# A fourth pair of split buffers in the expert stage, and expert weights read in pairs of adjacent rows

## The chip, the core and the metric

The kernel runs on one NeuronCore of one Trainium2 chip. The metric is the device time of one execution in microseconds (us), as the median of several runs. The engines are TensorE (PE; its weight loads are listed as PEld), VectorE (DVE), ScalarE (ACT), GpSimd (POOL) and SyncE (SP), which here only issues DMAs. They run beside each other and wait for each other by semaphores.

## The reference, cut to what matters

Two layers of a transformer trunk run over 640 tokens (512 latent, 128 context; width 1024, f32). Each layer has three token mixers behind one input projection, a merge, an output projection, and then a mixture of 16 experts of which each token uses two:

```
lg = t @ w_rg + b_rg;  grp = argmax(lg)                  # one of 4 groups
le = t @ w_re + b_re;  top 2 of the 4 experts of the group, weights top_w
hid = silu(t @ w_eg[e]) * (t @ w_eu[e])                  # 1024 -> 256, twice
y   = sum over the two experts e of gate[e] * (hid @ w_ed[e])   # 256 -> 1024
x   = x + gt2 * y
```

The change is in this expert part only.

## The kernel before

A layer first projects, mixes and merges (some 750 us, PE working almost without a pause); then comes the router, and then the *expert stage*, in which every expert works on a block of up to 128 token rows, gathered by index. The stage is the two stretches of some 190 us around 800 to 1000 and 1785 to 1975 us. `g` counts the rounds of the stage, `turn` counts pairs of experts, and `expert_steps` runs a prologue, two steps written out, a loop over `turn`, and an epilogue, on each engine with its own `prologue`, `step` and `epilogue`.

**Units.** An expert has six weight units of 128x1024 f32 (512 KB): four of gate and up (two chunks of 128 input features each, `q` 0 to 3) and two of down (`q` 4 and 5). SP loads them, two DMAs to a unit, into 12 raw slots (`raw` 0 to 5, `raw_more` 0 to 5), two experts ahead: `load` waits (L736) until DVE has made the low part of the unit that was in the slot.

**Splitting.** PE multiplies f32 numbers as the sum of a rounded high part and a rest, in three passes (hi·hi, hi·lo, lo·hi). ACT makes the high part (`half`, L1194, `w_hi`), DVE the rest (`low`, L1734, `w_lo`); both go into a ring of `SPL` = 3 pairs of buffers, by `j % SPL`. `half` waits until the unit has landed (`s_rawx`) and until PE has used the unit three before it (`r_used`). The semaphore `r_used` starts at `SPL` more than its base, which is what makes it "three before".

**A step of one expert e**, in the order of each engine's own program:

- PE: `gate_up(e)`, 24 matmuls into one PSUM bank (L2280; six to a unit, 512 moving columns: 256 of gate and 256 of up); `turn_rows(e+1)`, 8 transposes of the next expert's gathered rows `xg` (L2271); `down(e-1)`, 12 matmuls (L2297); `turn_hidden(e)`, 2 transposes (L2287).
- ACT: `half` of units 1 and 2; `result(e-2)`, which copies the finished rows to `yo` (L1211) and issues their store (L1213); `half` of units 3 and 4 and of the two down units of expert e-1; `silu(e)` (`hg`, L1203), which waits until PE has used unit 4; `turned_rows(e+1)` (`xT_hi`, L1199), which waits for the transposes.
- DVE: `low` of units 1 and 2; `turned_hidden(e-1)` (`hidT_hi`, `hidT_lo`, L1751, L1753); `low` of the other four; `hidden(e)` (`hid`, L1745), after `silu`; `turned_rows(e+1)` (`xT_lo`, L1739), after ACT's `xT_hi`.
- POOL: the gather of `xg` two experts ahead (L830).

So gate and up of an expert come before down of the expert before it, and each engine keeps this order whatever is ready.

At the end of the first layer's stage the first four units of the next layer (`v`) are split by ACT and DVE as well, three into the ring and the fourth into a pair of its own, `w_v3` (ring place `SPL + 1`), which lies behind the tiles of the expert stage and is idle during the stage.

Of the kernel before, what the change touches and what calls it, by code (L numbers as in the profile page):

```python
# [13 lines left out]
F32 = mybir.dt.float32  # L14
# [104 lines left out]

N_BR = 3  # L120
RAW, SPL = 6, 3
EXU = 12


# [75 lines left out]
def ds(a, n):  # L200
    return bass.ds(a, n)


def build(nc, a, out_yp, out_ys, out_st, out_ck, out_cv):
    with ExitStack() as ctx:
# [283 lines left out]
        w_out_u = a["w_out"].rearrange("l (k p) n -> p (l k) n", p=P)  # L489
        w_ada_u = a["w_ada"].rearrange("l d n -> (l d) n")  # L490
        b_ada_u = a["b_ada"].rearrange("l (b c n) -> l (b c) n", b=ADA_BLOCKS, c=2)
        w_eg_u = a["w_exp_gate"].rearrange("l e (k p) f -> p (l e k) f", p=P)
        w_eu_u = a["w_exp_up"].rearrange("l e (k p) f -> p (l e k) f", p=P)
        w_ed_u = a["w_exp_down"].rearrange("l e (k p) n -> (l e k p) n", p=P)

        def u_cols(u):
# [14 lines left out]

        def lo_of(ring):
            return w_lo[:, ring, :] if ring < SPL else (w_more, w_v3, w_lr)[ring - SPL][:, 1, :]

        def unit_slot(l, u):

# [86 lines left out]
        def _(sp):  # L603
# [83 lines left out]
            for l in range(DEPTH):  # L687
# [36 lines left out]
                with sp.Fori(0, now) as r:  # L724
                    g = (done + r) * ROUND_UNITS

                    sp.wait_ge(r_lo, SET + EXU + g)
                    hold(sp)

                    def load(turn, j, e, q):  # L730


                        sp.wait_ge(r_lo, SET + g + turn * EXU + j + 1)
                        if isinstance(turn, int) and turn == 0 and j < RAW:
                            wait_free(LAST[l][j])
                        dst = raw_slot(j % EXU)  # L736
                        if q < 4:
                            c = (l * NE + e) * KC + 2 * q
                            dst = dst.rearrange("p (k i f) -> p k i f", k=2, i=2)
                            sp.dma_start(dst[:, :, 0, :], w_eg_u[:, ds(c, 2), :]).then_inc(s_rawx[j % EXU], 16)  # L740
                            sp.dma_start(dst[:, :, 1, :], w_eu_u[:, ds(c, 2), :]).then_inc(s_rawx[j % EXU], 16)
                        else:
                            c = (l * NE + e) * 2 + q - 4

                            sp.dma_start(dst[:, 0:512], w_ed_u[ds(c * P, P), 0:512]).then_inc(s_rawx[j % EXU], 16)
                            sp.dma_start(dst[:, 512:], w_ed_u[ds(c * P, P), 512:D]).then_inc(s_rawx[j % EXU], 16)

                    def prologue():
                        for q in range(4):
                            load(0, q, 0, q)  # L750

                    def step(turn, i, first=False, last=False):
                        e = turn * 2 + i
                        for j, q in in_order(i):
                            load(turn, j, e if q < 4 else e - 1, q)

                    def epilogue():
                        for q in (4, 5):
                            load(NE // 2 - 1, 6 + q, NE - 1, q)

                        for j in range(NEXT_V):
                            sp.wait_ge(r_lo, SET + g + NE // 2 * EXU + j + 1)
                            if l + 1 < DEPTH:
                                for kk in range(2):
                                    sp.dma_start(raw[:, j, 512 * kk:512 * kk + 512].rearrange("p (k n) -> p k n", k=1),
                                                 w_in_u[:, ds((l + 1) * KC + 2 * j + kk, 1), C_GV:C_GV + 512]).then_inc(s_rawx[j], 16)
                            else:
                                hold(sp)
                                sp.sem_inc(s_rawx[j], 32)

                    expert_steps(sp, prologue, step, epilogue)
# [11 lines left out]
        def _(pool):  # L783
# [18 lines left out]
            for l in range(DEPTH):  # L802

                if l:
                    before = rounds_before(pool, l)
                    pool.wait_ge(r_used, SET + SPL + before * ROUND_UNITS)
                    hold(pool)
                    pool.sem_inc(s_split, NEXT_V)
                for u in range(NEXT_V if l else 0, UNITS):
# [37 lines left out]
        def _(act):  # L847
# [32 lines left out]
            for l in range(DEPTH):  # L880
# [302 lines left out]
                with act.Fori(0, now) as r:  # L1183
# [5 lines left out]
                    def half(turn, j):  # L1189

                        act.wait_ge(s_rawx[j % EXU], expert_landed(g, turn, j))

                        act.wait_ge(r_used, SET + g * ROUND_UNITS + turn * EXU + j + 1)
                        nc.scalar.copy(w_hi[:, j % SPL, :], raw_slot(j % EXU)).then_inc(r_hi, 1)  # L1194

                    def turned_rows(turn, e):

# [1 line left out]
                        nc.scalar.copy(xT_hi[:, e % 2, :, :], pair(0, 1024).rearrange("p (k n) -> p k n", k=KC)).then_inc(r_Thi, 1)  # L1199

                    def silu(turn, e, used):
                        act.wait_ge(r_used, SET + SPL + g * ROUND_UNITS + turn * EXU + used)
                        A(hg[:, e % 2, :], ps[:, 4 + e % 2, 0:FE], ACT.Silu).then_inc(r_hg, 1)  # L1203

                    def result(turn, e):


                        act.wait_ge(r_used, SET + SPL + g * ROUND_UNITS + turn * EXU + (10 + 6 * e if e < 1 else EXU))

                        act.wait_ge(r_ys[e % 2], SET + (g * (NE // 2) + turn + e // 2) * 16)  # L1210
                        nc.scalar.copy(yo[:, e % 2, :], pair(1, 1024)).then_inc(r_yo, 1)  # L1211
                        act.wait_ge(r_yo, SET + g * NE + turn * 2 + e + 1)
                        act.dma_start(ye_d[ds((turn * 2 + e) * SLOTS, SLOTS), :], yo[:, e % 2, :]).then_inc(r_ys[e % 2], 16)  # L1213
# [20 lines left out]
                    def epilogue():  # L1234
                        for j in (10, 11):
                            half(NE // 2 - 1, j)
                        result(NE // 2 - 1, 0)
                        result(NE // 2 - 1, 1)

                        for j in range(NEXT_V):  # L1240
                            if l + 1 < DEPTH:
                                act.wait_ge(s_rawx[j], expert_landed(g, NE // 2, j))
                                if j < SPL:
                                    act.wait_ge(r_used, SET + g * ROUND_UNITS + NE // 2 * EXU + j + 1)
                                nc.scalar.copy(hi_of(ring_of(j)), raw_slot(j)).then_inc(r_hi, 1)
                        if l + 1 == DEPTH:
                            act.drain()
                            act.sem_inc(r_hi, NEXT_V)
# [15 lines left out]
        def _(dve):  # L1264
# [24 lines left out]
            for l in range(DEPTH):  # L1289
# [407 lines left out]
                with dve.Fori(0, now) as r:  # L1697
# [33 lines left out]

                    def low(turn, j):
                        dve.wait_ge(r_hi, SET + g * ROUND_UNITS + turn * EXU + j + 1)
                        V.tensor_tensor(w_lo[:, j % SPL, :], raw_slot(j % EXU), w_hi[:, j % SPL, :].bitcast(F32), ALU.subtract).then_inc(r_lo, 1)  # L1734

                    def turned_rows(turn, e):
                        dve.drain()
# [70 lines left out]
        @block.tensor  # L1808
        def _(pe):

            pe.sem_inc(r_used, SPL)
            set_semaphores(pe, 4)
            mm = nc.tensor.matmul
            tr = nc.tensor.transpose
# [1 line left out]
            def passes(ring):  # L1816

                return ((hi_of(ring), 0), (hi_of(ring), 1), (lo_of(ring), 0))

            def feature(l, what, n, b, act_pair, nk=KC, m=P, chunk0=0):  # L1820

# [46 lines left out]
            for l in range(DEPTH):  # L1868
# [381 lines left out]
                with pe.Fori(0, now) as r:  # L2250
# [10 lines left out]

                    def unit(turn, j):
                        pe.wait_ge(r_lo, SET + EXU + g * ROUND_UNITS + turn * EXU + j + 1)
                        return passes(j % SPL)

                    def turn_rows(turn, e):

                        pe.wait_ge(r_xg[e % 2], (g * (NE // 2) + turn + e // 2 + 1) * 16)
                        pe.wait_ge(r_Tlo, SET + g * NE + turn * 2 + e)
                        for k in range(KC):  # L2270
                            ins = tr(psf[:, k * P:(k + 1) * P], xg[:, e % 2, k * P:(k + 1) * P], ident)  # L2271
                        ins.then_inc(r_T, 1)

                    def gate_up(turn, e, first):
                        pe.wait_ge(r_Tlo, SET + g * NE + turn * 2 + e + 1)
                        for j in range(4):
                            for kk, ws in enumerate((unit(turn, first + j), passes((first + j) % SPL))):
                                k = 2 * j + kk
                                for q, (w, h) in enumerate(ws):
                                    ins = mm(ps[:, 4 + e % 2, :], (xT_hi, xT_lo)[h][:, e % 2, k, :], w[:, 512 * kk:512 * kk + 512],  # L2280
                                             start=(k == 0 and q == 0), stop=(k == KC - 1 and q == 2))
                            ins.then_inc(r_used, 1)

# [31 lines left out]

                    def epilogue():
                        down(NE // 2 - 1, 1, 10)
                        pe.wait_ge(r_used, SET + SPL + g * ROUND_UNITS + NE // 2 * EXU)
                        pe.wait_ge(r_lo, SET + EXU + (g + 1) * ROUND_UNITS)
                        hold(pe)  # L2320
                        pe.sem_inc(r_used, NEXT_V)
# [25 lines left out]
```

## Time and profile before

| | |
|---|---|
| runs, us | 2020.89, 2012.65, 2019.69; median 2019.69 |
| span of the profiled execution, us | 2015.7 |
| busy in the span: PE, PEld | 1774.4 us (88%), 1546.7 us (77%) |
| DVE, ACT, POOL | 1112.0 (55%), 699.8 (35%), 614.9 us (31%) |
| DMA | 323.94 MB in 301809 packets, mean 161 GB/s |
| mean granted TensorE clock | 0.948 |

The profiled execution is one more run than the three; its own time is its span, 4.0 us under their median. The shares are means over stages with different limits: in the projection stages PE is at work nearly all the time, DMA at a fifth to a half of its time; in the expert stage DVE, ACT and the DMA queues are near their limit as well. What the change is worth is to be read in the expert stage alone, by the wait that ends last there. Idle time of an engine that nobody waits for costs nothing.

### The profile page before, as it was taken

What the parts mean: (1) busy time and instruction counts of PE and PEld (TensorE: products, weight loads), DVE (VectorE), ACT (ScalarE), POOL (GpSimd) and SP (SyncE); (2) the same over time, 40 slices, a digit from 0 to 9 for tenths busy, and PEclk for the clock granted to TensorE, in tenths of its full rate; (3) what the DMA queues carried; (4) which work ended last, traced back from release to release, by engine and by line L of the source; (5) the groups of instructions that cost most, each with busy time, mean ns of one, the idle gap of its engine ahead of it and who ended that gap; (6) DMA issues with size and microseconds to landing.
All of it is one profiled execution on the core that took longest, in us unless ns stands there. A gap on an engine that the chain in (4) does not pass through costs nothing. (4 is left out here: it accounts for less than half of the span.)

```text
span 2015.7 us, 31581 instructions
## 1 busy us (share of the span) xinstructions
PE 1774.4 (88%) x11735; PEld 1546.7 (77%) x11735; DVE 1112.0 (55%) x1607; ACT 699.8 (35%) x1022; POOL 614.9 (31%) x414
## 2 busy tenths in 40 slices
PE   4899999999999995799659999999989999759990
PEld 0799999888898973667449999998879898647770
DVE  2357775555222255788673777655522322678885
ACT  2133332445000002677633333135420000237773
POOL 2443434322354440000114334333224445110001
PEclk8899999999999997899879999999999999869995
DMA  7322221212355566999772222231225556189985
GB/s 279 93 70 67 57 74 50 68 56 67 112 168 170 163 238 230 338 376 375 256 239 67 61 66 59 61 78 51 72 67 178 152 176 221 74 267 376 375 294 187
DMA packets 301809, 323.94 MB, mean 161 GB/s; under 512 B 46392, under 2 KB 244296, under 8 KB 301680
## 3 DMA queue, kind: packets, MB, share of 16 engines
q1 hardware_dynamic: 272992, 242.26, 38.3%
q10 hardware_dynamic: 21200, 52.65, 7.0%
q0 software_dynamic: 7488, 27.27, 3.6%
q8 instruction: 86, 1.41, 0.3%
q14 instruction: 43, 0.35, 0.1%
HBM read 288.22 MB, written 33.90 MB: 160 GB/s over the span
## 5 line engine op out<-in xcount | busy, mean ns | idle before, releaser
L797 POOL CAST w_hi<-raw 128x1024 fp32r<-128x1024 f32 (+1 forms) x173 | 171.6, 992 | 836.4 <-PE ps L1828 506.9
L1828 PE MATMUL ps<-hT_hi,w_hi 128*128 128x320 f32 x1728 | 401.9, 314 | 9.9 <-issue 4.0
L1828 PE MATMUL ps<-hT_hi,w_lo 128*128 128x320 f32 x1728 | 395.6, 310 | 0.0
L1828 PE MATMUL ps<-hT_lo,w_hi 128*128 128x320 f32 x1728 | 395.4, 310 | 0.0
L799 POOL TENSOR_TENSOR w_lo<-raw,w_hi 128x1024 fp32r<-128x1024 f32 (+1 forms) x173 | 375.2, 2169 | 25.6 <-issue 1.1
L1828 PEld LDWEIGHTS ps<-hT_hi,w_hi 128*128 128x128 f32 x1728 | 288.8, 189 | 18.7 <-issue 11.3
L1828 PEld LDWEIGHTS ps<-hT_lo,w_hi 128*128 128x128 f32 x1728 | 291.2, 189 | 0.0
L1828 PEld LDWEIGHTS ps<-hT_hi,w_lo 128*128 128x128 f32 x1728 | 290.7, 189 | 0.0
L830 POOL DMA_INDIRECT xg<-h_scratch,sidx x32 | 31.2, 975 | 398.8 <-PE ps L2271 281.5
L1127 ACT ACTIVATE sg<-ps 128x640 f32<-128x640 f32 x32 | 22.5, 704 | 359.3 <-PE ps L1828 359.3
L2280 PE MATMUL ps<-w_hi,xT_hi 128*128 128x512 f32 x256 | 109.7, 429 | 40.5 <-DVE w_lo L1734 40.5
L1734 DVE TENSOR_TENSOR w_lo<-raw,w_hi 128x1024 fp32r<-128x1024 f32 x96 | 113.1, 1220 | 13.3 <-ACT w_hi L1194 12.3
L1734 DVE TENSOR_TENSOR w_lo<-raw_more,w_hi 128x1024 fp32r<-128x1024 f32 x96 | 113.3, 1220 | 9.7 <-ACT w_hi L1194 9.5
L1194 ACT CAST w_hi<-raw_more 128x1024 fp32r<-128x1024 f32 x96 | 96.9, 1048 | 31.2 <-PE ps L2280 20.8
L1194 ACT CAST w_hi<-raw 128x1024 fp32r<-128x1024 f32 x96 | 96.3, 1049 | 30.5 <-PE ps L2280 20.1
L1497 DVE SCALAR_TENSOR_TENSOR s_sb<-ps,con 128x384 f32<-128x384 f32 (+2 forms) x80 | 40.8, 552 | 113.4 <-PE ps L2075 113.4
L2280 PEld LDWEIGHTS ps<-w_hi,xT_hi 128*128 128x128 f32 x256 | 49.4, 193 | 69.5 <-DVE w_lo L1734 60.9
L2280 PE MATMUL ps<-w_lo,xT_hi 128*128 128x512 f32 x256 | 102.6, 401 | 0.0
L2280 PE MATMUL ps<-w_hi,xT_lo 128*128 128x512 f32 x256 | 102.2, 399 | 0.0
L1567 DVE TENSOR_TENSOR sg<-sg,ps 128x640 f32<-128x640 f32 x16 | 13.1, 822 | 155.9 <-PE ps L1828 155.9
L1828 PE MATMUL ps<-yT_hi,w_hi 128*128 128x320 f32 x384 | 93.0, 323 | 0.0
L1828 PE MATMUL ps<-yT_hi,w_lo 128*128 128x320 f32 x384 | 87.3, 308 | 0.0
(307 smaller groups left out, 3089.8 us busy)
## 6 DMA issues: line engine op xcount, KB each, us to landing
raw<-in_w_in SPq DMA_DIRECT2D x104, 512.0 KB, 4.1
raw<-in_w_ada SPq DMA_DIRECT2D x90, 512.0 KB, 6.6
raw_more<-in_w_exp_down SPq DMA_DIRECT2D x72, 256.0 KB, 6.9
raw<-in_w_exp_gate SPq DMA_DIRECT2D x68, 256.0 KB, 6.0
raw<-in_w_exp_up SPq DMA_DIRECT2D x68, 256.0 KB, 7.7
expert_scratch<-yo ACTq DMA_DIRECT2D x32, 512.0 KB, 6.2
raw_more<-in_w_exp_gate SPq DMA_DIRECT2D x60, 256.0 KB, 6.3
raw_more<-in_w_exp_up SPq DMA_DIRECT2D x60, 256.0 KB, 7.8
```

The lines of the kernel that those rows point to most:

```text
L797: nc.gpsimd.tensor_copy(hi[:, 0:n], raw[:, slot, 0:n])
L799: nc.gpsimd.tensor_tensor(lo[:, 0:n], raw[:, slot, 0:n], hi[:, 0:n].bitcast(F32), ALU.subtract).then_inc(s_split, 1)
L830: nc.gpsimd.indirect_dma_start(out=xg[:, e % 2, :], out_offset=None, in_=h2_d, in_offset=bass.IndirectOffsetOnAxis(ap=sidx[:, e:e + 1].bit ...
L1127: A(in_two(sg[:, i, :]), two(merge_pair(n, 2 * i)), ACT.Sigmoid).then_inc(s_sig, 1)
L1194: nc.scalar.copy(w_hi[:, j % SPL, :], raw_slot(j % EXU)).then_inc(r_hi, 1)
L1497: ins = V.scalar_tensor_tensor(s_sb[:, i, b, lo_:hi_], ps[:, score_bank(i, b), lo_:hi_], float(HD) ** -0.5, strip[:, lo_:hi_], ALU.mult, A ...
L1567: V.tensor_tensor(in_two(sg[:, 1, :]), in_two(sg[:, 1, :]), two(merge_pair(n, 3)), ALU.mult).then_inc(s_zm, 1)
L1734: V.tensor_tensor(w_lo[:, j % SPL, :], raw_slot(j % EXU), w_hi[:, j % SPL, :].bitcast(F32), ALU.subtract).then_inc(r_lo, 1)
L1828: ins = mm(ps[0:m, 2 * b + c, 0:HT], w[:, k * m:(k + 1) * m], act_pair[h][:, chunk0 + k, HT * c:HT * (c + 1)], start=(k == 0 and i == 0), ...
L2280: ins = mm(ps[:, 4 + e % 2, :], (xT_hi, xT_lo)[h][:, e % 2, k, :], w[:, 512 * kk:512 * kk + 512], start=(k == 0 and q == 0), stop=(k == KC ...
```

## The change

The ring of the expert stage gets a fourth pair (`EX_SPL` = 4), which is the idle `w_v3`; `ex_hi`, `ex_lo` and `ex_passes` take the place of `hi_of`, `lo_of` and `passes` there, and all counts of `r_used` start one higher. Gate and up weights are cut otherwise: chunk pair j of 256 input features has feature 2p + i of the pair on partition p, so that a partition reads two rows of 256 f32 that lie one behind the other in memory, 2 KB in one piece instead of two of 1 KB. Each DMA now fills the left (gate) or right (up) half of the slot. Correspondingly the transposes of `xg` take every second column, and a gate/up matmul reads its 512 moving columns as two runs of 256. The down weights are loaded as two halves of 64 partitions with full rows (4 KB a piece) instead of two column halves of 128 partitions (2 KB a piece). The number and the order of the instructions on each engine stay, and so does the number of DMAs.

```diff
 RAW, SPL = 6, 3
+EX_SPL = 4
...
-        w_eg_u = a["w_exp_gate"].rearrange("l e (k p) f -> p (l e k) f", p=P)
-        w_eu_u = a["w_exp_up"].rearrange("l e (k p) f -> p (l e k) f", p=P)
+        w_eg_u = a["w_exp_gate"].rearrange("l e (j p i) f -> p (l e j) (i f)", p=P, i=2)
+        w_eu_u = a["w_exp_up"].rearrange("l e (j p i) f -> p (l e j) (i f)", p=P, i=2)
...
+        def ex_hi(j):
+            return hi_of(j % EX_SPL if j % EX_SPL < SPL else SPL + 1)
+        def ex_lo(j):
+            return lo_of(j % EX_SPL if j % EX_SPL < SPL else SPL + 1)
...
                         if q < 4:
-                            c = (l * NE + e) * KC + 2 * q
-                            dst = dst.rearrange("p (k i f) -> p k i f", k=2, i=2)
-                            sp.dma_start(dst[:, :, 0, :], w_eg_u[:, ds(c, 2), :]).then_inc(s_rawx[j % EXU], 16)
-                            sp.dma_start(dst[:, :, 1, :], w_eu_u[:, ds(c, 2), :]).then_inc(s_rawx[j % EXU], 16)
+                            c = (l * NE + e) * (KC // 2) + q
+                            for i, w_ in enumerate((w_eg_u, w_eu_u)):
+                                sp.dma_start(dst[:, 512 * i:512 * i + 512].rearrange("p (o n) -> p o n", o=1), w_[:, ds(c, 1), :]).then_inc(s_rawx[j % EXU], 16)
                         else:
...
-                            sp.dma_start(dst[:, 0:512], w_ed_u[ds(c * P, P), 0:512]).then_inc(s_rawx[j % EXU], 16)
-                            sp.dma_start(dst[:, 512:], w_ed_u[ds(c * P, P), 512:D]).then_inc(s_rawx[j % EXU], 16)
+                            for i in range(2):
+                                sp.dma_start(dst[i * HD:(i + 1) * HD, :], w_ed_u[ds(c * P + i * HD, HD), :]).then_inc(s_rawx[j % EXU], 16)
...
-                        nc.scalar.copy(w_hi[:, j % SPL, :], raw_slot(j % EXU)).then_inc(r_hi, 1)
+                        nc.scalar.copy(ex_hi(j), raw_slot(j % EXU)).then_inc(r_hi, 1)
...
-                                if j < SPL:
-                                    act.wait_ge(r_used, SET + g * ROUND_UNITS + NE // 2 * EXU + j + 1)
+                                act.wait_ge(r_used, SET + g * ROUND_UNITS + NE // 2 * EXU + j + 1)
...
-                        V.tensor_tensor(w_lo[:, j % SPL, :], raw_slot(j % EXU), w_hi[:, j % SPL, :].bitcast(F32), ALU.subtract).then_inc(r_lo, 1)
+                        V.tensor_tensor(ex_lo(j), raw_slot(j % EXU), ex_hi(j).bitcast(F32), ALU.subtract).then_inc(r_lo, 1)
...
-            pe.sem_inc(r_used, SPL)
+            pe.sem_inc(r_used, EX_SPL)
...
-                            ins = tr(psf[:, k * P:(k + 1) * P], xg[:, e % 2, k * P:(k + 1) * P], ident)
+                            ins = tr(psf[:, k * P:(k + 1) * P], xg[:, e % 2, 2 * P * (k // 2) + k % 2:2 * P * (k // 2 + 1):2], ident)
...
-                                    ins = mm(ps[:, 4 + e % 2, :], (xT_hi, xT_lo)[h][:, e % 2, k, :], w[:, 512 * kk:512 * kk + 512],
+                                    ins = mm(ps[:, 4 + e % 2, :].rearrange("p (i f) -> p i f", i=2), (xT_hi, xT_lo)[h][:, e % 2, k, :],
+                                             w.rearrange("p (i k f) -> p i k f", i=2, k=2)[:, :, kk, :],
```

The other edits put `EX_SPL` where `SPL` stood in waits on `r_used`.

## Rows read from the trace of the kernel before

**Rows 1.** The page's costliest groups: ACT's casts of the expert stage

```profile
L1194 ACT CAST w_hi<-raw_more 128x1024 fp32r<-128x1024 f32 x96 | 96.9, 1048 | 31.2 <-PE ps L2280 20.8
L1194 ACT CAST w_hi<-raw 128x1024 fp32r<-128x1024 f32 x96 | 96.3, 1049 | 30.5 <-PE ps L2280 20.1
```

**Rows 2.** Stretches: us, busy of PE, PEld, DVE, ACT, POOL; clock, DMA share, GB/s

```profile
850.00:900.00 50.00, 45.46 (x214) 35.40 (x213) 43.35 (x46) 37.39 (x41) 3.76 (x4) 1.00 1.07 378
903.51:914.44 10.93, 9.92 (x47) 7.71 (x47) 9.48 (x11) 8.26 (x10) 0.94 (x1) 1.00 1.07 375
```

**Rows 3.** The chain in order of time, one expert: start us, us, what

```profile
1867.87 1.02 ACT yo L1211
...
1869.63 1.06 ACT w_hi L1194
...
1870.71 1.23 DVE w_lo L1734
...
1871.99 3.03 PE ps L2280 x12
1875.02 0.89 PE ps L2271 x8
...
1878.78 1.02 ACT yo L1211
```

**Rows 4.** Waits from 850 to 950: total us, times, longest us

```profile
ACT w_hi L1194 <- PE ps L2280: 9.9, 9, 1.1
ACT w_hi L1194 <- ACT yo L1211: 7.6, 10, 0.8
...
DVE xT_lo L1739 <- ACT xT_hi L1199: 3.9, 9, 0.5
```

**Rows 5.** ACT in order of time: start us, us, what [idle before, releaser]

```profile
893.75 2.96 ACT L1194 CAST w_hi<-raw_more 128x1024 fp32r<-128x1024 f32 x3 [0.74 <-ACT yo L1211]
897.80 1.05 ACT L1194 CAST w_hi<-raw_more 128x1024 fp32r<-128x1024 f32 x1 [1.09 <-PE ps L2280]
899.18 0.38 ACT L1203 ACTIVATE hg<-ps 128x256 f32<-128x256 f32 x1 [0.33 <-PE ps L2280]
900.05 1.02 ACT L1199 CAST xT_hi<-ps 128x1024 fp32r<-128x1024 f32 x1 [0.49 <-PE ps L2271]
```

**Rows 6.** DVE in order of time, the same expert

```profile
894.83 3.50 DVE L1734 TENSOR_TENSOR w_lo<-raw_more,w_hi 128x1024 fp32r<-128x1024 f32 x3
898.88 1.22 DVE L1734 TENSOR_TENSOR w_lo<-raw_more,w_hi 128x1024 fp32r<-128x1024 f32 x1 [0.56 <-ACT w_hi L1194]
...
901.10 1.22 DVE L1739 TENSOR_TENSOR xT_lo<-ps,xT_hi 128x1024 fp32r<-128x1024 f32 x1 [0.41 <-ACT xT_hi L1199]
```

**Rows 7.** Stretches with pieces of 1 KB, 2 KB, 4 KB, 512 B; 512 B to halves

```profile
902.00:903.50 1.50, 1.00 (x6) 0.59 (x4) 1.50 (x3) 1.50 (x3) 0.00 (x0) 1.00 1.11 350
...
976.50:979.50 3.00, 2.87 (x14) 2.11 (x12) 2.45 (x3) 3.00 (x4) 0.00 (x0) 1.00 1.06 388
1010.00:1020.00 10.00, 0.00 (x0) 0.00 (x0) 9.62 (x9) 3.44 (x3) 2.19 (x3) 0.50 1.02 407
562.30:562.70 0.40, 0.40 (x5) 0.40 (x4) 0.00 (x0) 0.00 (x0) 0.00 (x0) 1.00 1.02 301
573.70:573.90 0.20, 0.20 (x3) 0.20 (x2) 0.00 (x0) 0.00 (x0) 0.00 (x0) 1.00 0.98 289
```

**Rows 8.** DMA issues from 970.4 to 970.6: KB each, median us to landing

```profile
raw_more<-in_w_exp_down SPq DMA_DIRECT2D x2, 256.0 KB, 8.4
```

**Rows 9.** ACT in order of time: the last two casts of the first stage

```profile
986.59 2.15 ACT L1194 CAST w_hi<-raw_more 128x1024 fp32r<-128x1024 f32 x2
```

**Rows 10.** Stretches, L2271 alone: us, PE, PEld; clock, DMA share, GB/s

```profile
810.30:812.30 2.00, 1.94 (x8) 1.57 (x8) 0.50 1.10 360
898.90:900.10 1.20, 1.04 (x8) 0.80 (x7) 1.00 1.09 369
```

**Rows 11.** The chain in order of time, a projection stage

```profile
1668.88 10.75 PE ps L1828 x72
```

More of the change, by code:

```diff
@@ L805, in _ @@
                     before = rounds_before(pool, l)
-                    pool.wait_ge(r_used, SET + SPL + before * ROUND_UNITS)
+                    pool.wait_ge(r_used, SET + EX_SPL + before * ROUND_UNITS)
                     hold(pool)
@@ L1201, in silu @@
                     def silu(turn, e, used):
-                        act.wait_ge(r_used, SET + SPL + g * ROUND_UNITS + turn * EXU + used)
+                        act.wait_ge(r_used, SET + EX_SPL + g * ROUND_UNITS + turn * EXU + used)
                         A(hg[:, e % 2, :], ps[:, 4 + e % 2, 0:FE], ACT.Silu).then_inc(r_hg, 1)
                     def result(turn, e):
-                        act.wait_ge(r_used, SET + SPL + g * ROUND_UNITS + turn * EXU + (10 + 6 * e if e < 1 else EXU))
+                        act.wait_ge(r_used, SET + EX_SPL + g * ROUND_UNITS + turn * EXU + (10 + 6 * e if e < 1 else EXU))
                         act.wait_ge(r_ys[e % 2], SET + (g * (NE // 2) + turn + e // 2) * 16)
@@ L1818, in passes, with ex_passes @@
                 return ((hi_of(ring), 0), (hi_of(ring), 1), (lo_of(ring), 0))
+            def ex_passes(j):
+                return ((ex_hi(j), 0), (ex_hi(j), 1), (ex_lo(j), 0))
             def feature(l, what, n, b, act_pair, nk=KC, m=P, chunk0=0):
@@ L2263, in unit @@
                         pe.wait_ge(r_lo, SET + EXU + g * ROUND_UNITS + turn * EXU + j + 1)
-                        return passes(j % SPL)
+                        return ex_passes(j)
                     def turn_rows(turn, e):
@@ L2276, in gate_up @@
                         for j in range(4):
-                            for kk, ws in enumerate((unit(turn, first + j), passes((first + j) % SPL))):
+                            for kk, ws in enumerate((unit(turn, first + j), ex_passes(first + j))):
                                 k = 2 * j + kk
                                 for q, (w, h) in enumerate(ws):
-                                    ins = mm(ps[:, 4 + e % 2, :], (xT_hi, xT_lo)[h][:, e % 2, k, :], w[:, 512 * kk:512 * kk + 512],
+                                    ins = mm(ps[:, 4 + e % 2, :].rearrange("p (i f) -> p i f", i=2), (xT_hi, xT_lo)[h][:, e % 2, k, :],
+                                             w.rearrange("p (i k f) -> p i k f", i=2, k=2)[:, :, kk, :],
                                              start=(k == 0 and q == 0), stop=(k == KC - 1 and q == 2))
@@ L2317, in epilogue @@
                         down(NE // 2 - 1, 1, 10)
-                        pe.wait_ge(r_used, SET + SPL + g * ROUND_UNITS + NE // 2 * EXU)
+                        pe.wait_ge(r_used, SET + EX_SPL + g * ROUND_UNITS + NE // 2 * EXU)
                         pe.wait_ge(r_lo, SET + EXU + (g + 1) * ROUND_UNITS)
```

## The prediction

> **What bounds the kernel now.** I read the page's groups first, for the waits that the change aims at. In the expert stage ACT casts each 128x1024 weight unit (`w_hi`, L1194), DVE subtracts (`w_lo`, L1734) and PE multiplies. Before the casts ACT stood idle 20.8 + 20.1 = 40.9 us in all, most of it until PE had finished with an older unit [rows 1]: this is the three-deep ring, and a fourth pair would take that wait away. Whether it is worth anything must be read from the stage itself.
>
> The stretches come next. In the full part of the stage PE is busy 45.5 of 50 us and DVE 43.4, the DMA engines show a share of 1.07 at 378 GB/s, and one expert lasts 10.93 us [rows 2]. Three things are near their limit, so the reader has to find the one whose wait ends last. The chain in order of time shows it, expert after expert: ACT copies `yo` at 1867.87, casts the third gate/up unit at 1869.63, DVE makes its `w_lo` at 1870.71, PE runs the 12 matmuls of units three and four from 1871.99 and then the 8 transposes of the next expert's rows at 1875.02; ACT casts `xT_hi` and the next two units, and the next `yo` starts at 1878.78, 10.91 us after the first [rows 3]. Every link is program order on an engine, or data that was just made. None is a free split buffer.
>
> The ring's wait lies beside this chain. The sum of waits has it: 9.9 us in 9 waits over 100 us, 1.1 us each [rows 4]. ACT's rows show which unit it is: three casts run in one go at 893.75, and the sixth unit of the step (the second down unit, `d1`) is cast at 897.80 after 1.09 us idle, then `silu` (L1203) waits 0.33 us for PE's last gate/up matmul and `xT_hi` (L1199) 0.49 us for the transposes [rows 5]. On DVE the late cast delays `d1`'s subtraction by 0.56 us, but after `hidden` DVE stands idle again until ACT's `xT_hi` is there, 0.41 us in this expert [rows 6], 0.4 us on average and 9 times in 9 experts [rows 4]. So the delay is swallowed before the chain comes past DVE again.
>
> **The change part by part.** *Fourth pair.* The cast of unit j now waits for unit j-4 instead of j-3. `d1`'s cast then follows its neighbours at once: 893.75 + 2.96 = 896.71 instead of 897.80, ready at 897.8 instead of 898.9. DVE subtracts it from 898.33 (its three subtractions before end there: 894.83 + 3.50 [rows 6]) instead of 898.88. `silu` still waits for PE (899.18), `hidden` still for `silu` (ends 899.56 [rows 5], so `hidden` could end before 900.2), and `xT_lo` still for `xT_hi`, which starts at 900.05 because the transposes end there. `xT_lo` at 901.10 does not move, and with it nothing on the chain. Worth: 0. The stall goes two places: about 1.1 us from before `d1`'s cast to before `silu` (0.33 becomes 1.4 us), and about 0.6 us on DVE from before `w_lo` to before `hidden` and `xT_lo`. At the start of a layer's stage the fourth unit of the first expert is cast earlier too. PE's 24 matmuls of that expert run without a gap today, so this is 0 as well. The fourth of the next layer's `v` units now waits for a free buffer where it did not; it stands in ACT's order behind the last `yo`, which waits for PE's last use already: 0.
>
> *Larger pieces in the loads.* Per expert 2.097 MB of gate and up weights, 1.049 MB of down weights, 0.524 MB of rows in and 0.524 MB of results out: 4.194 MB, at 375 GB/s [rows 2] 11.18 us against a period of 10.93. The queue falls behind by a quarter of a microsecond per expert, and the lead it starts with pays for that: the last two loads, issued near 970.5, land 8.4 us later at 978.9, and the later of their two casts runs at 986.59 + 2.15 - 1.05 = 987.7 [rows 8, 9], 8.8 us later. No cast in the stage waits for a load: the waits of L1194 are for PE and for `yo` alone [rows 4]. After the change gate and up move in pieces of 2 KB instead of 1 KB. A stretch with pieces of 1 KB alone shows 350 GB/s, one with 2 KB alone 388, one with 4 KB alone 407 [rows 7]. So 2.097 MB take 5.40 us instead of 5.99, and 1.049 MB 2.58 instead of 2.70 at pieces of 4 KB: 11.18 - 0.71 = 10.47 us. The DMA engines would no longer be the slowest, yet nothing was waiting for them. Worth now: 0, with 8.8 us of cover, which grows.
>
> *Down weights by halves of 64 partitions.* The nearest rows are the branch weights that are loaded so already: pieces of 512 B to 64 partitions ran at 289 GB/s in the peak stretch, the same size to 128 partitions at 301 [rows 7]. Four per cent apart in so short a stretch is no difference: I take the full rate, 0; the other bound is half the rate, priced under the rivals.
>
> The Trainium skill, "SBUF — State Buffer", section "Door 1: The DMA port swizzle", speaks against this edit: 64 adjacent partitions reach 8 of the 16 ports, measured there at 196 GB/s for 1 MiB. By that figure the down weights would take an estimated 5.4 us per expert instead of 2.70, and the time would come out as in the second case below. The 289 GB/s here do not fit it.
>
> *Transposes with step two.* Since partition p now holds rows 2p and 2p+1, the 8 transposes per expert read every second column of `xg`. No row shows such a read. They lie on the chain, 0.89 us of it [rows 3]. Below: no change. Above: the first eight of the stage, at a granted clock of 0.50 (1.2 GHz), took 1.94 us against 1.04 at 1.00 (2.4 GHz) [rows 10], so a read at half pace would cost 0.90 us per expert, 29 us over 32. The nearest row in kind is the second, the same eight at the same clock, which differs in the step alone: I take 0 and keep 29 for the range.
>
> The Trainium skill, "SBUF — State Buffer", section "Specifications (TRN2)", gives lines of 16 bytes and the full rate from two hits per line, which a step of two in 4-byte numbers still makes; no run here shows it.
>
> *Gate and up matmuls over two runs of 256.* A matmul of 320 columns takes 10.75 / 72 = 0.149 us [rows 11], 0.47 ns per column. Two runs of 256 at that price make 0.239 us, and one of 512 now takes 3.03 / 12 = 0.253 [rows 3]. No room for a cost: 0. The number of instructions on every engine stays.
>
> **Sum.** The profiled execution has a span of 2015.7 us, 4.0 below the median of 2019.69. Five terms of 0 leave 2015.7, and the median where it was: 2019, rounded down.
>
> **The cases.** *1, no change:* as above, 2011 to 2027, which is the spread of the three runs before (2012.65 to 2020.89) and some room for terms of a few microseconds.
>
> *2, the halves load slowly, slower.* Place: the down units in SP's queue. At half of 407 GB/s 1.049 MB take 5.15 us, and an expert's traffic 11.18 - 0.59 - 2.70 + 5.15 = 13.04 us. That is 2.11 us per expert over 10.93, 34 us over 16, of which the twelve raw slots hold two experts, 22 us, ahead. ACT's casts would then wait for loads, 12 us per layer, 24 in all: 2044. It decides from 22/16 = 1.37 us per expert on, a traffic of 12.3 us, where the down weights run at under 239 GB/s. The 289 of the nearest row stand against it; the short stretch that shows them speaks for some doubt.
>
> *3, the transposes pay for the step, slower.* They are on the chain, so each 0.1 us counts 3.2 us: 2048 at half pace, beyond 0.5% from 0.31 us per expert on. Nothing in the profile speaks for or against.
>
> *4, the ring's wait was on the path after all, faster.* DVE's 0.56 us for 30 experts would be 17 us, 2003; all of ACT's 40.9 us, 1979. The chain and DVE's idle time before `xT_lo` speak against it; that all three engines run within 10% of the period speaks for some unseen gain from looser waits.
>
> **How the numbers follow.** Case 1 has 0.68, case 2 0.10, case 3 0.10, case 4 0.12. The predicted time is that of case 1, 2019. The range goes from 2008 to 2036: case 1 whole, the milder half of cases 2 and 3, and little of case 4, about 8 in 10. A measurement of this kernel can tell about 0.5%, 10 us, from no change: faster than that 0.11 (case 4), slower 0.21 (2, 3, and a tail of 1), the same 0.68.
>
> **What would show it.** Right: an expert still lasts 10.9 us; the chain runs through the same links; the wait of `w_hi` on PE is gone from the stage, and the waits of `hg` on PE grow from 0.3 to about 1.4 us each; DVE's idle time before `xT_lo` grows to about 1 us; the DMA share falls below 1 and loads no longer land later from expert to expert. Wrong: a period under 10.6 us (case 4); ACT's casts waiting for a DMA (case 2); eight transposes over 1.04 us (case 3); gate/up matmuls spaced wider than 0.23 us.

## The result, and the profile after

The changed kernel takes 2075.15 us (median of 4 runs, 2067.2 to 2089.59) against 2019.45 for the kernel before on the same chip: a ratio of 1.029, 95% interval 1.026 to 1.031 (the ratios are estimated from the single runs and differ a little from the quotient of the two medians). It is slower by 56 us, outside the range of the prediction. The profiled execution (2089.59, span 2087.8) is the slowest of the four: it is 72 us longer than the profiled execution before, and those 72 us are what the rows below explain.

The start of every `yo` copy measures the two expert stages, on the kernel before and then after (count, ns min/median/max, first and last start in us):

```profile
L1211 ACT COPY yo<-ps x16: 1012/1014/1016, 837.5 to 994.5; 128x1024 f32<-128x1024 f32 x16
L1211 ACT COPY yo<-ps x16: 1012/1013/1016, 1813.4 to 1970.3; 128x1024 f32<-128x1024 f32 x16
```

```profile
L1219 ACT COPY yo<-ps x16: 1006/1011/1017, 837.4 to 1030.0; 128x1024 f32<-128x1024 f32 x16
L1219 ACT COPY yo<-ps x16: 1003/1012/1017, 1851.0 to 2042.2; 128x1024 f32<-128x1024 f32 x16
```

From the first to the last `yo` it was 157.0 and 156.9 us; now it is 192.6 and 191.2. That is 69.9 of the 72.1 us, all inside the expert stages. The page's chain (as shares of the span; `SPq` is SP's queue of DMA issues) and its groups say which wait is new; they answer to [rows 1]. The last line is from the page of the kernel before:

```profile
PE 12%; SPq 5%; DVE 3%; issue 3%; DMA 2%; ACT 1%; DVEq 1%; POOL 0%; POOLq 0%; ACTq 0%
...
L1202 ACT CAST w_hi<-raw 128x1024 fp32r<-128x1024 f32 x80 | 81.8, 1049 | 45.2 <-DMA raw<-in_w_exp_up 28.3
...
L1202 ACT CAST w_hi<-raw_more 128x1024 fp32r<-128x1024 f32 x64 | 66.7, 1049 | 42.3 <-DMA raw_more<-in_w_exp_down 29.3
...
raw<-in_w_exp_up SPq DMA_DIRECT2D x68, 256.0 KB, 16.0
```

```profile
raw<-in_w_exp_up SPq DMA_DIRECT2D x68, 256.0 KB, 7.7
```

The casts now wait for loads, and SP's queue, which issues them, stands on the chain that ended last. A load of `w_exp_up` takes 16.0 us from issue to landing, 7.7 before. The stretches, to be read beside [rows 2], show when it begins (columns as there):

```profile
850.00:900.00 50.00, 45.34 (x207) 35.10 (x206) 41.79 (x45) 35.73 (x39) 3.75 (x4) 1.00 1.04 322
900.00:950.00 50.00, 36.62 (x160) 26.31 (x158) 32.06 (x35) 28.11 (x31) 3.75 (x4) 1.00 1.05 296
950.00:1000.00 50.00, 35.74 (x150) 24.94 (x150) 32.89 (x35) 28.40 (x31) 1.88 (x2) 1.00 1.05 282
```

The DMA share is full in all three, and the engines move 322, 296 and 282 GB/s. In the kernel before the share was full too from 850 to 950 us, at 378 and 374 GB/s; its loads then ended near 979 us. Up to about 895 us PE does not feel the lower rate: twelve raw slots are two experts of lead. Then the lead is gone, and every expert lasts as long as its traffic (4.19 MB at 282 GB/s are 14.9 us): `yo` starts at 905.92, 920.95 and 936.02, 15.05 us apart.

```profile
905.92 1.01 ACT L1219 COPY yo<-ps 128x1024 f32<-128x1024 f32 x1
907.64 1.05 ACT L1202 CAST w_hi<-raw 128x1024 fp32r<-128x1024 f32 x1 [0.71 <-DMA raw<-in_w_exp_up]
...
910.43 1.05 ACT L1202 CAST w_hi<-raw 128x1024 fp32r<-128x1024 f32 x1 [1.74 <-DMA raw<-in_w_exp_up]
...
920.95 1.01 ACT L1219 COPY yo<-ps 128x1024 f32<-128x1024 f32 x1
...
936.02 1.01 ACT L1219 COPY yo<-ps 128x1024 f32<-128x1024 f32 x1
```

The view of the DMA engines in 40 slices of 1.25 us (900 to 950 us) shows why; the kernel before first, then after:

```profile
GB/s 347 349 353 379 403 388 408 388 364 349 347 351 381 401 403 409 381 354 350 347 356 397 406 397 405 374 354 343 352 356 388 406 396 401 377 349 351 345 361 401
```

```profile
DMA  9999999999999999999999999999999999999999
GB/s 402 400 310 231 225 238 206 285 274 326 419 395 387 326 239 216 244 193 243 306 300 370 408 392 349 247 208 223 203 236 262 334 339 392 411 380 251 234 218 226
```

Before, the rate swings between about 350 and 405, which fits the rates of the two piece sizes in [rows 7]. After, the engines show 9 in every slice and the rate swings between about 400 and about 220: 18 of the 40 slices are under 260, with a mean of 227. Engines that are just as busy at little more than half the rate, in phases, look like one kind of load that runs slowly; which kind, the first experiments tell.

### The profile page after: what moved, and what is told of

Same layout as the page of the kernel before. It is cut to its first block and busy times, and to the rows that moved or that the text cites. A ratio compares the mean times of both kernels' runs of the same rounds, so it can differ in the third digit from the quotient of the medians.

```text
span 2087.8 us, 31582 instructions
## 1 busy us (share of the span) xinstructions
PE 1797.5 (86%) x11735; PEld 1551.7 (74%) x11735; DVE 1125.6 (54%) x1607; ACT 699.3 (33%) x1022; POOL 613.2 (29%) x414
## 5 line engine op out<-in xcount | busy, mean ns | idle before, releaser
L2291 PE MATMUL ps<-w_hi,xT_hi 128*128 128x512 f32 x192 | 86.0, 448 | 65.6 <-DVE w_lo L1741 65.5
L1741 DVE TENSOR_TENSOR w_lo<-raw,w_hi 128x1024 fp32r<-128x1024 f32 x80 | 95.7, 1221 | 27.5 <-ACT w_hi L1202 27.0
L2291 PEld LDWEIGHTS ps<-w_hi,xT_hi 128*128 128x128 f32 x192 | 37.5, 195 | 97.2 <-DVE w_lo L1741 91.5
L1202 ACT CAST w_hi<-raw 128x1024 fp32r<-128x1024 f32 x80 | 81.8, 1049 | 45.2 <-DMA raw<-in_w_exp_up 28.3
L1741 DVE TENSOR_TENSOR w_lo<-raw_more,w_hi 128x1024 fp32r<-128x1024 f32 x64 | 77.7, 1221 | 25.8 <-ACT w_hi L1202 25.8
L1839 PE MATMUL ps<-yT_lo,w_hi 128*128 128x320 f32 x384 | 87.3, 308 | 0.0
L1839 PEld LDWEIGHTS ps<-yT_hi,w_hi 128*128 128x128 f32 x384 | 62.6, 188 | 30.0 <-ACT sg L1135 25.9
L1202 ACT CAST w_hi<-raw_more 128x1024 fp32r<-128x1024 f32 x64 | 66.7, 1049 | 42.3 <-DMA raw_more<-in_w_exp_down 29.3
```

The lines of the kernel that those rows point to most:

```text
L1202: nc.scalar.copy(ex_hi(j), raw_slot(j % EXU)).then_inc(r_hi, 1)
L1741: V.tensor_tensor(ex_lo(j), raw_slot(j % EXU), ex_hi(j).bitcast(F32), ALU.subtract).then_inc(r_lo, 1)
L1839: ins = mm(ps[0:m, 2 * b + c, 0:HT], w[:, k * m:(k + 1) * m], act_pair[h][:, chunk0 + k, HT * c:HT * (c + 1)], start=(k == 0 and i == 0), ...
L2291: ins = mm(ps[:, 4 + e % 2, :].rearrange("p (i f) -> p i f", i=2), (xT_hi, xT_lo)[h][:, e % 2, k, :], w.rearrange("p (i k f) -> p i k f", ...
```

## The experiments

**Which part of the change.** Theory H: the down loads to 64 adjacent partitions are the slow kind. Rival R: the row pairs of gate and up are. One run takes the halves out of the changed kernel, one puts them alone into the kernel before.

```
 e1, against the changed kernel
-  for i in range(2):
-      sp.dma_start(dst[i * HD:(i + 1) * HD, :], w_ed_u[ds(c * P + i * HD, HD), :]).then_inc(s_rawx[j % EXU], 16)
+  sp.dma_start(dst[:, 0:512], w_ed_u[ds(c * P, P), 0:512]).then_inc(s_rawx[j % EXU], 16)
+  sp.dma_start(dst[:, 512:], w_ed_u[ds(c * P, P), 512:D]).then_inc(s_rawx[j % EXU], 16)
 e2, against the kernel before: the same four lines with - and + exchanged
```

> The changed kernel with the down weights loaded as before, two column halves to 128 partitions; fourth pair and row pairs stay. Theory H (a load to 64 adjacent partitions runs at a fraction of the rate, and the DMA queue has become the bound): back to 2019, 2011 to 2027; an expert lasts 10.9 us to the end of the stage, no cast waits for a load, the DMA share falls below 1. Rival R (the gate and up loads of row pairs are the slow ones, since their pieces of 2 KB share the queue in another order): still 2060 to 2080, casts wait for loads.

> The kernel before with the down weights loaded in halves of 64 partitions, and nothing else changed. Theory H: slow by this edit alone, 2060 to 2090, with casts waiting for loads from about 55 us into each layer's stage on. Rival R: 2019, 2011 to 2027. A third view, S (it takes both, halves and row pairs, to make the queue too slow): between 2025 and 2050.

Measured: e1 2025.04 us, ratio 1.0033 (1.0022 to 1.0044); e2 2092.41 us, ratio 1.036 (1.032 to 1.040). The halves alone make the kernel before slower than the whole change does, and without them the change costs 7 us. Theory H has both signs right; e2 is 2 us above its range. Rival R and view S have fallen.

**What about a half is slow.** Two things differ from a load of 128 partitions: the number of partitions and pieces, and that they are neighbours. Run e5 keeps two loads per unit, 64 partitions each, in pieces of 4 KB, and takes every second partition. Run e6 takes all 128 partitions in one load.

```
 e5, against the changed kernel
+  w_ed_i = w_ed_u.rearrange("(r i) n -> i r n", i=2)
   for i in range(2):
-      sp.dma_start(dst[i * HD:(i + 1) * HD, :], w_ed_u[ds(c * P + i * HD, HD), :]).then_inc(s_rawx[j % EXU], 16)
+      sp.dma_start(dst[i:P:2, :], w_ed_i[i, ds(c * HD, HD), :]).then_inc(s_rawx[j % EXU], 16)
 e6, against the changed kernel, in place of both loads
+  sp.dma_start(dst, w_ed_u[ds(c * P, P), :]).then_inc(s_rawx[j % EXU], 16)
+  sp.sem_inc(s_rawx[j % EXU], 16)
```

> The changed kernel with the same two 64-partition loads per down unit, of the even and of the odd partitions in place of the lower and the upper 64: the same pieces of 4 KB, the same count, the same bytes. Theory H with the cause in where the partitions lie (adjacent partitions share ways into the memory, as the Trainium skill's page on SBUF has it): 2019, 2011 to 2027. Theory H with the cause in the small number of partitions or pieces of one load: 2060 to 2085, as the changed kernel. Rival R: 2060 to 2085 too.

> The changed kernel with each down unit loaded in one DMA of 128 partitions by 4 KB. Theory H: 2019, 2011 to 2027, with the lowest DMA load of all (an estimate of 10.5 us per expert by the stretches of 2 KB and 4 KB pieces before). If pieces of 4 KB were themselves slow beside the other queues: 2040 or more. Rival R: 2060 to 2080.

Measured: e5 2024.85 us, 1.0034 (1.0024 to 1.0045); e6 2023.48 us, 1.0025 (1.0012 to 1.0038). The same pieces to even and odd partitions cost nothing. In the slices of e5 (900 to 950 us) the half rate is gone:

```profile
GB/s 382 403 377 324 300 306 370 393 392 390 411 393 420 392 418 397 405 344 388 406 387 377 302 349 411 392 387 411 416 397 379 392 410 405 344 346 383 410 374 374
```

The loads of e5 also read every second row of the weights in memory, where a half reads 64 rows in a run; but e6 reads 128 rows in a run and is as fast, so the order in memory is not the cause. So it is where the partitions lie that costs the rate, neither their number nor the size of the pieces. This is what the Trainium skill says in "SBUF — State Buffer", section "Door 1: The DMA port swizzle": 64 adjacent partitions reach 8 of the 16 ports. The traces agree in kind: 227 GB/s in the slow slices against about 400, near the 196 that it gives for such a load by itself, though part of the 227 are other transfers; and no loss with even and odd partitions, which by the mapping in that section touch all sixteen.

**The other two parts, each alone.** The 7 us of e1 and e5, and the 5.5 of e6, are left for the fourth pair and the row pairs.

```
 e3, against the kernel before: EX_SPL = 4, ex_hi, ex_lo, ex_passes and the waits with EX_SPL, as in the change; nothing else
 e4, against the kernel before: w_eg_u, w_eu_u, their loads, the transposes with step two and the
     matmuls over two runs, as in the change; three pairs, down loads by columns
```

> The kernel before with the fourth pair of split buffers alone; loads, transposes and matmuls as before. Theory Z (the ring's wait lies beside the chain, the prediction's term of 0): within 0.2% of the kernel before, an expert every 10.92 us, while the wait for PE before the sixth cast is gone, the one before silu grows to about 1.5 us and DVE's before xT_lo to about 1.1 us. Rival G (looser waits give something back): 2010 or less. Rival L (the fourth pair is what the changed kernel without slow loads loses, 6 us): 2022 to 2026.

> The kernel before with the row pairs alone: gate and up loads in pieces of 2 KB, transposes that read every second column, gate and up matmuls over two runs of 256; three pairs, down weights by columns. Theory T (a transpose pays a little for the step, 1.11 us for eight in place of 1.03, on the chain): an expert every 10.98 to 11.0 us, 2.4 us over 32 experts, 2020 to 2025; loads land 2 to 3 us sooner than before and nothing gains by it. Rival L (the fourth pair is the loser): 2018.

Measured: e3 2019.31 us, 1.0007 (0.9995 to 1.0018), as theory Z has it; e4 2021.04 us, 1.0010 (1.0000 to 1.0021), within the range of theory T. Neither reaches 0.5%, and the time of e4 alone hardly tells theory T from no change; its rows below do. The sum of waits of e3 from 850 to 950 us answers to [rows 4]:

```profile
ACT hg L1212 <- PE ps L2292: 13.9, 9, 1.6
DVE xT_lo L1747 <- ACT xT_hi L1208: 9.6, 9, 1.1
```

The cast's wait for PE is gone from the list, `silu` now waits 1.54 us each time and `xT_lo` 1.07 us: the stall went where the prediction put it, and the time stays. The transposes and their weight loads in e4, and then in the kernel before (count, ns min/median/max):

```profile
L2283 PEld LDWEIGHTS ps<-con,xg x256: 194/209/231, 809.7 to 1958.0; 128*128 128x128 f32 x128
L2283 PE MATMUL ps<-con,xg x256: 270/283/463, 809.8 to 1958.1; 128*128 128x128 f32 x128
```

```profile
L2271 PEld LDWEIGHTS ps<-con,xg x256: 137/141/231, 810.3 to 1951.9; 128*128 128x128 f32 x128
L2271 PE MATMUL ps<-con,xg x256: 270/272/449, 810.4 to 1952.0; 128*128 128x128 f32 x128
```

With the step of two the weight load of a transpose takes 209 ns in place of 141, and the transpose 283 in place of 272; most of the cost is in the load, so it seems to be `xg` that is loaded there. On the chain (first start to last end) eight make 0.96 us in e6 against 0.89 [rows 3]: 0.07 us an expert, 2.2 us over 32.

**What the chain would give.** With the loads repaired the change gains nothing because the ring was not on the chain. The chain has one cast in it that four pairs allow to be moved: the first gate/up unit of the next expert goes into the buffer of the third unit of this one, free before PE's fourth unit and the transposes, while ACT stands idle before `silu`. So in each step of ACT, and alike of DVE, that unit goes ahead of `silu` and `hidden`.

```
 e7 (on e6) and e8 (on e3): ACT's step, and DVE's in the same way with low and turned_hidden
-  for j, q in units[:2]:
-      half(turn, j)
+  half(turn, units[1][0])
   if not first:
       result(turn, i - 2)
   for j, q in units[2:]:
       half(turn, j)
+  half(turn, units[0][0] + 6)
   silu(turn, i, units[3][0] + 1)
 prologue: range(5) units in place of range(4); epilogue: unit 11 alone in place of 10 and 11
```

> The changed kernel with each down unit in one load of 128 partitions, and one move in program order: ACT casts and DVE subtracts the first gate/up unit of the next expert ahead of silu, xT_hi, hidden and xT_lo, not behind them, which only four pairs allow (its buffer is free when PE has used the third unit, not the fourth). Theory C (the period is the chain from xT_hi through two casts, yo, the third cast, its subtraction and 12 matmuls to the transposes): one cast of 0.95 us leaves the chain, an expert lasts about 10.0 to 10.2 us, 0.8 to 0.95 us over 30 experts, 24 to 28 us: 1995 to 2003. Rival D (the queue cannot bring 4.19 MB in 10 us and the lead of twelve slots does not pay for it): 2008 to 2020, casts waiting for loads late in the stage. Rival N (another link closes the loop at once, PE's wait for the first unit of an expert): 2015 to 2023.

> The kernel before with the fourth pair and the same move, and with loads, transposes and matmuls as before. Theory C: 2.4 us less in the transposes than the run with row pairs, if the loads keep up: 1990 to 2000. Rival D (at 11.18 us of traffic per expert, by pieces of 1 KB, a period of 10.0 us uses up 1.2 us of lead per expert, 19 us of about 22 in 16 experts): casts wait for loads in the last experts, up to 10 us per layer more than the run with row pairs.

Measured: e7 2016.69 us, 0.9991 (0.9982 to 1.0001); e8 2015.28 us, 0.998 (0.997 to 0.999). Theory C missed both, by 14 us or more. The time of e7 lies in the ranges of rivals D and N alike. It is not D: no cast of e7 waits for a load. It is N in that another link closes a loop of the same length, but not the link that N named: PE no longer waits for the first unit. The chain in e7, one expert (start us, us, what):

```profile
1880.62 1.02 ACT yo L1219
...
1882.42 1.06 ACT w_hi L1202
...
1883.50 1.24 DVE w_lo L1740
...
1884.78 3.03 PE ps L2289 x12
1887.81 0.95 PE ps L2280 x8
1888.76 2.79 PE ps L2307 x12
...
1891.66 1.03 ACT yo L1219
```

`yo`, which now stands behind one cast in place of two, is reached before PE has finished the down matmuls that it copies (L2307), and waits for them; and the next cast stands behind `yo`. From `yo` to `yo` it is 11.04 us. So `yo` has to go behind the casts that it holds up.

```
 e9 (on e7), e10 (on e8), e11 (e10 with the whole down loads of e6): ACT's step
-  half(turn, units[1][0])
+  for j, q in units[1:4]:
+      half(turn, j)
   if not first:
       result(turn, i - 2)
-  for j, q in units[2:]:
+  for j, q in units[4:]:
       half(turn, j)
```

> The run with whole down loads and the first unit early, and ACT's yo moved behind the fourth gate/up cast in place of the first. In the run before this, a second loop of the same length had closed: PE's down matmuls, yo, third cast, subtraction, 12 matmuls, transposes, down matmuls. Theory C2 (with yo behind the casts, neither loop holds; PE's own 9.5 us of work per expert and its wait for two subtractions are left): an expert about 10.0 us, 1988 to 1998. Rival D (the loads become the bound; 4.19 MB per expert, at 383 GB/s 10.9 us, and a lead of some 20 us per layer): 2000 to 2012, casts waiting for loads. Rival N (a third loop): 2012 to 2020.

> The same two moves on the kernel before with the fourth pair, loads and transposes as before (gate and up in pieces of 1 KB, down by columns). Theory C2: 1985 to 1995 if the loads keep up; by the traffic of 11.18 us per expert they don't (Rival D): casts wait for loads in the last third of each stage, 1998 to 2010.

> As the run before, with each down unit in one load of 128 partitions by 4 KB: no row pairs, so the transposes keep their 1.03 us. Theory C2: 1985 to 1995; Rival D at an estimate of 11.0 us of traffic per expert: 1995 to 2008. Against the run with row pairs it tells whether the larger gate and up pieces earn back the 2.4 us that the transposes pay for them.

Measured: e9 **1987.82 us**, 0.985 (0.983 to 0.987), at the lower edge of theory C2; e10 2000.05 us, 0.991 (0.989 to 0.993); e11 1996.13 us, 0.989 (0.987 to 0.991), both as rival D has it. All three beat the kernel before, e9 by 31 us. Its stretches beside [rows 2]:

```profile
850.00:900.00 50.00, 49.49 (x234) 39.76 (x235) 47.32 (x51) 41.87 (x47) 4.69 (x5) 1.00 1.04 400
900.00:950.00 50.00, 49.36 (x235) 39.68 (x234) 47.14 (x52) 41.38 (x46) 4.68 (x5) 1.00 1.04 402
```

PE is busy 49.5 of 50 us, against 45.5, so PE is now close to its limit. The loads are the next one, and here the row pairs pay. Idle time before the casts, in e9 and then in e11, which differ in the row pairs alone (us, times):

```profile
L1202 ACT CAST w_hi<-raw x80: 1042/1050/1059, 812.7 to 1924.7; 128x1024 fp32r<-128x1024 f32 x80
...
  DMA raw<-in_w_exp_up: 1.7, 4
  DMA raw_more<-in_w_exp_up: 1.4, 3
```

```profile
  DMA raw_more<-in_w_exp_up: 14.4, 20
  DMA raw<-in_w_exp_up: 13.2, 19
```

With pieces of 2 KB the queue brings 402 GB/s, and the casts lose 3 us to it; with pieces of 1 KB they lose 28. Between e9 and e11 lie 8 us, 0.4% of the whole. Their intervals against the kernel before just overlap, but the slowest run of e9 took 1988.70 us and the fastest of e11 1993.85. The transposes' 2.2 us go the other way, so some 10 of the 25 us of waiting show in the time; that the rest lies beside other work is an inference.

One question was left: does this order need the fourth pair?

```
 e12, against e9
-EX_SPL = 4
+EX_SPL = 3
 and for the next layer's units the wait on r_used for the first three alone, as before the change
```

> The fastest kernel so far (row pairs, whole down loads, first unit early, yo behind the fourth cast) with three pairs in place of four. The cast of the next expert's first unit then waits for the fourth gate/up unit, not the third, some 1.4 us later, and silu and xT_hi behind it start about 0.4 us later. Theory V (the order needs the fourth pair): 0.3 to 0.6 us more per expert, 1996 to 2007. Rival W (with PE at 9.5 of 9.9 us the late cast is hidden behind PE's down matmuls, and the fourth pair is worth nothing here either): 1985 to 1992.

Measured: 2016.88 us, 0.9991 (0.9978 to 1.0005): all of the gain is gone, more than theory V said. ACT in order of time shows the loop:

```profile
1892.21 1.05 ACT L1202 CAST w_hi<-raw_more 128x1024 fp32r<-128x1024 f32 x1 [1.60 <-PE ps L2291]
1893.16 1.01 ACT L1219 COPY yo<-ps 128x1024 f32<-128x1024 f32 x1
...
1894.83 3.12 ACT L1202 CAST w_hi<-raw_more 128x1024 fp32r<-128x1024 f32 x3 [0.66 <-ACT yo L1219]
```

The fourth gate/up cast must wait until PE has used the first unit of the same expert (1.60 us). Behind it stand `yo`, three casts and `xT_hi`, which PE needs before it can use the first unit of the next expert. I had looked at the late first unit and not at this one. The fourth pair is worth 0 in the old order and 29 us in this one.

## Why the prediction was wrong, and where it was right

**The step that failed** is the down weights by halves: "Four per cent apart in so short a stretch is no difference: I take the full rate, 0". The row that carried it was a stretch of 0.2 us with pieces of 512 B [rows 7], 58 KB in all; from it I priced megabytes in pieces of 4 KB. Measured, the edit costs 74 us alone (e2 against the kernel before, 2092.41 - 2017.97). The trace of the kernel before shows how little the row could carry. The stretch lies inside one half of 128 KB, which the engines moved between 573.40 and 574.20:

```profile
573.40:574.20 0.80, 0.80 (x7) 0.80 (x6) 0.00 (x0) 0.00 (x0) 0.00 (x0) 1.00 0.56 164
```

That is 164 GB/s over its 131 KB, rise and fall included, and the 289 are the peak between them: neither is a rate that lasts. The passage of the Trainium skill that I set against the row ("SBUF — State Buffer", "Door 1: The DMA port swizzle") was right, and case 2, to which I gave 0.10, is what happened: place, sign, mechanism (ACT's casts wait once the lead of twelve slots is used up) and the mark that I had named for it, casts that wait for a DMA.

**The price of case 2 was too small too**: 2044 against 2075. It charged half rate to the down weights' own bytes, 13.04 us per expert, where the late experts take 15.05. (15.05 for all sixteen would by its own sum make 88 us, more than was measured: the earlier loads ran faster, and at the 322 GB/s of 850 to 900 us an expert's 4.19 MB take 13.0 us.) What it left out shows in a slow stretch of the changed kernel, 917.50 to 922.50 us, in which only SP's loads moved:

```profile
DMA packets 426, 1.12 MB, mean 223 GB/s; under 512 B 71, under 2 KB 71, under 8 KB 426
q1 hardware_dynamic: 426, 1.12, 103.8%
```

The 355 packets that are not under 512 B are pieces of 4 KB of down weights or of 2 KB of gate and up. By an estimate from their number and the bytes they are about 190 and 165: 0.78 MB of down weights, some 155 GB/s, where case 2 took half of 407, and 0.34 MB of gate and up, which go to 128 partitions. So loads to 128 partitions are caught in the slow phases. That this is because they share the ports with the half is the likely reading; no run here separates it.

**Terms that held.** *Fourth pair*: 0, measured +0.07% with an interval that includes 0 (e3); both stalls went where the sum had put them, 1.4 us foreseen before `silu` and 1.54 found, about 1 us before `xT_lo` and 1.07 found. *Larger pieces*: worth 0 while nothing waits for loads (e4), but the queue did gain: in e4 loads of `w_exp_up` land in 5.6 to 5.7 us, in the kernel before in 7.7 to 7.8. *Gate and up matmuls over two runs*: 0; the 12 on the chain take 3.04 to 3.06 us in e6 against 3.03 [rows 3]. *Transposes with step two*: I took 0 from a range of 0 to 0.90 us; it is 0.07 us per expert, 2.2 us in all, so case 3 did not happen, but the step is not free. If it is `xg` that is loaded, the full rate from two hits per line, which the prediction took from the Trainium skill ("SBUF — State Buffer", "Specifications (TRN2)"), does not show here: 209 ns against 141.

**What is not settled.** e1 is 7 us slower than the kernel before, where the two parts alone are slower by 1.3 (e3) and 3.0 us (e4), neither clear of the noise. The transposes explain 2.2. In the profiled executions of e1 and e6 the last down matmuls of each stage add some 1.6 us (the last section); one or two us are left without a row. Nor is it settled why the 512 B pieces of [rows 7] peaked at 289 GB/s into 64 adjacent partitions; no run here repeats that load for longer.

## What to carry to other kernels

A load to 64 adjacent partitions ran here at about half the rate and took its neighbours in the queue with it; to split a transfer in two, split the columns or take even and odd partitions. A rate from a fraction of a microsecond in a trace is no rate: where the Trainium skill says half and a short row says full, the price of being wrong (here 56 us against nothing to gain) belongs in the forecast. A looser buffer ring was worth nothing by itself; here it paid when the program order was changed so that work moved into the stall that it freed, and then one more loop, found by reading the new chain, had to be cut.

## What the runs showed that I had not expected

The 12 last down matmuls of a stage, after PE has stood idle some 2.1 us in both, took 3.04 us in the kernel before and 4.62 us in e6. The granted clock was 1.00 (2.4 GHz) in the first and 0.66 over the stretch in the second, so part of it ran at 1.2 GHz (the kernel before, then e6):

```profile
1967.00:1970.00 3.00, 2.76 (x12) 2.17 (x12) 1.32 (x2) 0.00 (x0) 0.00 (x0) 1.00 0.39 157
```

```profile
1975.00:1980.00 5.00, 4.61 (x12) 3.20 (x12) 1.45 (x2) 0.00 (x0) 0.00 (x0) 0.66 0.26 105
```

It does not go with the halves or the row pairs: in e3, which has neither, the same 12 matmuls show 1.00 in the first stage and 0.68 in the second. What decides between the two is not in these traces.
